# Attention two: scores as three rounded products, with the modulation pieces, the context pairs and the last output block rearranged around them

## The edit

- The scores of a head become six rounded products (three for each token tile). Queries and keys are split into high and low parts: ScalarE rounds (`round_q`, `q_out`), VectorE subtracts (`query_low`, `keys_low`), into tiles of `b_hi` and `b_lo`. GpSimd's copy of the query is dropped.
- The modulation pieces: the last 15 of `od_shift` stand in the first key block, two a step; its turn in the first half of the second key block; the first eight pieces of `od_scale` in that block's second half. So the last eight heads have one piece each instead of two.
- The context pairs are spread 2, 3, 3 over three query blocks, and the low parts of steps 5 and 6 move ahead of the rotation (`rope`) and into it.
- The last output block makes its last four steps tile by tile, and all four additions of the first tile stand ahead of those of the second.

```diff
-        k_T = view(R1, 4, 512)
+        k_hi = [b_hi[:, 4 * i + 2:4 * i + 4, :] for i in range(4)]
+        k_lo = [b_lo[:, 4 * i + 2:4 * i + 4, :] for i in range(4)]
...
-        CTX_PAIRS = ((0, 1, 2, 3), (4, 5, 6, 7))
+        CTX_PAIRS = ((0, 1), (2, 3, 4), (5, 6, 7))
...
-            def stage_q(h, par):
-                if not isinstance(h, int) or h >= 2:
-                    pool.wait_ge(scores, HEAD2 + h - 1)
-                nc.gpsimd.tensor_copy(q_stage2[:, par, :], q_T[:, span(h, 1), :].rearrange("p a t -> p (a t)")).then_inc(q_staged, 1)
-
-            def head_slots(i, slots):
-                for j in slots:
-                    stage_q(4 * i + j + 1, (j + 1) % 2)
-                    if j == 0:
-                        pool.wait_ge(pv_done, HEAD2 + 4 * i + 2)
-                        nc.gpsimd.tensor_copy(v_stage2, v_tok2[:, :, span(i * HD, HD)]).then_inc(v_staged, 1)
-                    for half in range(2):
-                        load_half("od_scale", "od", 1, 4 * i + j + 1, half)
-
-            pool.wait_ge(q_T_ready, 5)
-            stage_q(0, 0)
             first_loads("od_scale", "od", 1, "od_shift")
-            with pool.Fori(0, 3) as i:
-                head_slots(i, range(4))
-            head_slots(3, range(3))
+            load_mod("od_scale", "od", 1, 1, 5)
+            for h in range(15):
+                if h % 4 == 0:
+                    pool.wait_ge(pv_done, HEAD2 + h + 2)
+                    nc.gpsimd.tensor_copy(v_stage2, v_tok2[:, :, span(h // 4 * HD, HD)]).then_inc(v_staged, 1)
+                for piece in (range(10 + 2 * h, 12 + 2 * h) if h < 8 else range(h + 18, h + 19) if h < 14 else ()):
+                    load_half("od_scale", "od", 1, piece // 2, piece % 2)
             first_loads("od_gate", "od", 2, "od_scale")
             load_mod("od_gate", "od", 2, 1, KT)
...
                 act.wait_ge(q_tr, n + 1)
-                src = acc[1][:, :].rearrange("p (a n) -> p a n", a=2) if n == 5 else aux[:, 0:2, :]
-                dst = (q_T[:, FT * n:FT * (n + 1), :] if n < 4 else k_T[:, 2 * (n - 4):2 * (n - 4) + 2, :])
-                nc.scalar.activation(dst, src if n >= 4 else src.rearrange("p a (h t) -> p (a h) t", t=T),
-                                     ACT.Copy).then_inc(q_T_ready, 1)
+                if n < 4:
+                    nc.scalar.activation(q_T[:, FT * n:FT * (n + 1), :], aux[:, 0:2, :].rearrange("p a (h t) -> p (a h) t", t=T),
+                                         ACT.Copy).then_inc(q_T_ready, 1)
+                else:
+                    src = acc[1][:, :].rearrange("p (a n) -> p a n", a=2) if n == 5 else aux[:, 0:2, :]
+                    for a in range(2):
+                        e = nc.scalar.activation(k_hi[2 * n - 8 + a], src[:, a, :].rearrange("p (a t) -> p a t", a=2), ACT.Copy)
+                    e.then_inc(q_T_ready, 1)
+
+            def round_q(h, tile):
+
+                nc.scalar.activation(b_hi[:, span(tile, 1), :], q_T[:, span(h, 1), :], ACT.Copy).then_inc(q_rounded, 1)
...
+                split_hi(b + 1, (5, 6, 7))
+                ctx_pair(pairs[0])
                 split_hi(b + 2, (0, 1))
-                if n < 2:
+                ctx_pair(pairs[1])
+                split_hi(b + 2, [2])
+                if n:
                     ctx_pair(pairs[2])
-                split_hi(b + 2, [2])
-                if n < 2:
-                    ctx_pair(pairs[3])
                 split_hi(b + 2, [3])
...
                 if m == 1:
+                    round_q(0, 0)
+                    round_q(1, 1)
                     nc.scalar.activation(root_one[:], ones[:, 0:1], ACT.Exp)
...
                     e.then_inc(exp_done, 1)
+                    if not first or j >= 1:
+                        prob_copy(h - 1, 1)
+                    if j < 2 or not last:
+                        round_q(h + 2, 4 * (i + j // 2) + j % 2)
                     split_hi(ahead[0], [ahead[1]])
                     if first and j == 2:
                         q_out(5)
-                    if not first or j >= 1:
-                        prob_copy(h - 1, 1)
                     if j == 2 and not first:
                         z_round(i - 1)
                     split_hi(ahead[0], [ahead[1] + 1])
-            with act.Fori(2, 4) as i:
-                head_slots(i, True)
+            head_slots(2, True)
+            head_slots(3, True, last=True)
...
                 nc.vector.tensor_tensor(t2[:, :, :, 0:half], src[:, :, :, half:HD], sin[:, :, :, 0:half], ALU.mult)
+                if between:
+                    between()
                 link(nc.vector.tensor_tensor(t2[:, :, :, half:HD], src[:, :, :, 0:half], sin[:, :, :, half:HD], ALU.mult))
                 nc.vector.tensor_tensor(src, t1, t2, ALU.add).then_inc(q_roped, 1)
...
             split_lo(b + 1, (2, 3))
             for n in range(3):
                 b = BLOCK["evq"] + n
-                pairs = CTX_PAIRS[n] if n < 2 else ()
+                pairs = CTX_PAIRS[n]
                 dve.wait_ge(acc_free, 2 + ACC["evq"] + n + 1)
                 if n < 2:
                     head_norm(n, q_sb[n % 2].rearrange("p (h d) -> p h d", h=8), 0)
                     split_lo(b + 1, [4])
-                    if n == 0:
-                        ctx_scale(0)
-                rope(q_sb[n % 2].rearrange("p (t h d) -> p t h d", t=TT, h=FT), FT)
+                    ctx_scale(pairs[0])
+                    split_lo(b + 1, [5])
+                    rope(q_sb[n % 2].rearrange("p (t h d) -> p t h d", t=TT, h=FT), FT, between=lambda: split_lo(b + 1, [6]))
+                else:
+                    ctx_scale(pairs[0])
+                    rope(q_sb[n % 2].rearrange("p (t h d) -> p t h d", t=TT, h=FT), FT, between=lambda: split_lo(b + 1, [4]))
+                    split_lo(b + 1, (5, 6))
+                split_lo(b + 1, [7])
+                ctx_low(pairs[0])
+                ctx_scale(pairs[1])
+                split_lo(b + 2, (0, 1))
+                ctx_low(pairs[1])
+                if n:
+                    ctx_scale(pairs[2])
+                split_lo(b + 2, [2])
+                if n:
+                    ctx_low(pairs[2])
                 if n == 2:
-                    split_lo(b + 1, [4])
-                for i, (ahead, steps) in enumerate(((b + 1, [5]), (b + 1, [6, 7]), (b + 2, [0, 1]), (b + 2, [2]))):
-                    split_lo(ahead, steps)
-                    if n < 2:
-                        ctx_low(pairs[i])
-                        if pairs[i] < 7:
-                            ctx_scale(pairs[i] + 1)
-                    else:
-                        halves("od_shift", 16 + i, 1)
+                    halves("od_shift", 16, 1)
                 split_lo(b + 2, [3])
             dve.wait_ge(acc_free, 2 + ACC["evq"] + 4)
             rope(q_sb[1].rearrange("p (t h d) -> p t h d", t=TT, h=FT), FT)
-            each_ahead(BLOCK["evkv"], lambda i: halves("od_shift", 20 + i, 1))
+            each_ahead(BLOCK["evkv"], lambda i: halves("od_shift", 17 + 2 * i, 2 if i < 7 else 1))
             dve.wait_ge(acc_free, 2 + ACC["evkv"] + 2)
             head_norm(2, q_sb[0].rearrange("p (h d) -> p h d", h=8), 1)
             rope(q_sb[0][:, 0:512].rearrange("p (t h d) -> p t h d", t=TT, h=2), 2)
 
+            def keys_low(m):
+
+                dve.wait_ge(q_T_ready, 5 + m)
+                src = aux[:, 0:2, :] if m == 0 else acc[1][:, :].rearrange("p (a n) -> p a n", a=2)
+                for a in range(2):
+                    e = nc.vector.tensor_tensor(k_lo[2 * m + a], src[:, a, :].rearrange("p (a t) -> p a t", a=2),
+                                                k_hi[2 * m + a].bitcast(F32), ALU.subtract)
+                e.then_inc(k_low, 1)
+
+            def query_low(h, tile):
+
+                dve.wait_ge(q_rounded, h + 1)
+                nc.vector.tensor_tensor(b_lo[:, span(tile, 1), :], q_T[:, span(h, 1), :], b_hi[:, span(tile, 1), :].bitcast(F32),
+                                        ALU.subtract).then_inc(q_staged, 1)
+
             def last_keys_beside(i):
 
-                if i < 3:
-                    halves("od_shift", 28 + (i + 1 if i else 0), 1 if i else 2)
-                elif i < 7:
-                    turn_parts("od_shift", 0, 0, 3, raw_temp, i - 3, 1)
+                if i == 4:
+                    keys_low(0)
+                    query_low(0, 0)
+                    query_low(1, 1)
+                if i < 4:
+                    turn_parts("od_shift", 0, 0, 3, raw_temp, i, 1)
+                else:
+                    halves("od_scale", 2 * i - 8, 2)
...
@@ -1888,16 +1912,21 @@
                     for tt in range(TT):
                         nc.vector.tensor_scalar(prob2[:, p, tt, :], prob2[:, p, tt, :], soft[:, p, tt:tt + 1], None,
                                                 ALU.mult).then_inc(prob_ready, 1)
+                    if first and j == 2:
+                        keys_low(1)
                     split_lo(ahead[0], [ahead[1]])
```

(96 more changed lines are left out.)

## What the kernel has to compute

```python
def _modulation(cvec, w, b):
    m = jax.nn.silu(cvec) @ w + b
...
def _attention_layer(x, ctx, cos, sin, c, c_ctx, mod_w, mod_b, pre_g, post_g, w_in, q_norm, k_norm, sink, w_out, need_ctx_out):
    shift, scale, gate = _modulation(c, mod_w, mod_b)
    shift_c, scale_c, gate_c = _modulation(c_ctx, mod_w, mod_b)
    h = _rmsnorm(x, pre_g) * (1 + scale) + shift
    hc = _rmsnorm(ctx, pre_g) * (1 + scale_c) + shift_c
    proj = h @ w_in
    qA, qB = _split_q(proj[..., :Q_W])
    kA, vA, kB, vB = _split_kv(proj[..., Q_W:Q_W + KV_W])
    z = proj[..., Q_W + KV_W:]
    kA_c, vA_c, kB_c, vB_c = _split_kv(hc @ w_in[:, Q_W:Q_W + KV_W])
    ...
    outA = _dense_attention(qA, jnp.concatenate([kA, kA_c], axis=1), jnp.concatenate([vA, vA_c], axis=1))
    outB = _window_attention(_rope(qB, cos, sin), _rope(kB, cos, sin), vB, kB_c, vB_c, sink)
    y = jnp.concatenate([outA, outB], axis=-1) * jax.nn.silu(z)
    x = x + gate * _rmsnorm(y @ w_out, post_g)
```

## Baseline

| | |
|---|---|
| time, median of 3 runs | 1821.98 us (1821.2 to 1822.25) |
| the profiled execution: time, span | 1822.73 us, 1821.1 us |
| busy shares: TensorE, VectorE, ScalarE, GpSimd | 99%, 81%, 50%, 6% |
| chain that ended last: TensorE, VectorE, DMA | 94%, 3%, 1% |
| TensorE's waits for others, 1060 to 1450 us (attention two) | 2.3 us, 1.2 us and 0.7 us, one each |
| granted TensorE clock, 1080 to 1130 us; each later stretch to 1440 us | 0.97; 1.00 |
| VectorE busy in the head slots 1338 to 1378 us; 1378 to 1418 us | 33.41 of 40 us; 33.43 of 40 us |

### One profiled run, no edit

How to read it: one execution, slowest core, us unless ns; L and a number is a source line. 1 busy time by engine, 2 the same in 40 slices (tenths; PEclk the granted TensorE clock), 3 DMA queues, 4 the chain that set the end, 5 groups by cost and what they waited for, 6 DMA issues and landing times.

```text
span 1821.1 us, 26041 instructions
## 1 busy us (share of the span) xinstructions
PE 1797.9 (99%) x9838; PEld 1554.6 (85%) x9838; DVE 1472.1 (81%) x1712; ACT 903.2 (50%) x1176; POOL 112.5 (6%) x217
## 2 busy tenths in 40 slices
PE   8999999999999999999999999999999999999998
PEld 7899988788888888888888887888888888888986
DVE  6899998878888897889887888855788778897854
ACT  6444566555434433553354557523656546445453
POOL 0000000000000000000000000001111010001000
PEclk9999999999999999999999999999999999999999
DMA  8756447777786787778977866754665784878562
GB/s 324 257 176 197 153 159 297 257 243 265 256 291 227 257 292 233 245 259 291 247 250 270 316 229 208 234 182 153 218 215 199 277 291 136 278 242 284 189 228 96
DMA packets 191304, 429.02 MB, mean 236 GB/s; under 512 B 12512, under 2 KB 12896, under 8 KB 189792
## 3 DMA queue, kind: packets, MB, share of 16 engines
q1 hardware_dynamic: 158560, 323.74, 52.3%
q0 software_dynamic: 27648, 100.68, 16.6%
q10 hardware_dynamic: 4992, 3.16, 0.7%
HBM read 423.33 MB, written 4.21 MB: 235 GB/s over the span
## 4 chain that ended last, share of the span: by engine, by line
PE 94%; DVE 3%; ACT 1%; issue 1%; DMA 1%; DVEq 0%; SPq 0%; ACTq 0%; POOLq 0%
PE banks L2089 23%; PE banks L2134 14%; PE banks L2135 14%; PE banks L2136 14%; PE banks L2095 12%; PE banks L2080 4%; PE banks L2082 4%; PE banks L2081 4%; PE banks L2444 2%; PE banks L2460 2%; PE banks L2197 1%; PE banks L2435 1%; ACT w_hi L552 0%; DMA scratch<-in_x 0%; DVE w_lo L1157 0%
## 5 line engine op out<-in xcount | busy, mean ns | idle before, releaser
L552 ACT ACTIVATE w_hi<-raw 128x1024 fp32r<-128x1024 f32 x552 | 579.2, 1058 | 644.4 <-PE banks L2136 319.6
L1157 DVE TENSOR_TENSOR w_lo<-raw,w_hi 128x1024 fp32r<-128x1024 f32 x552 | 666.6, 1221 | 234.1 <-ACT w_hi L552 231.7
L2089 PE MATMUL banks<-a_pair,w_hi 128*128 128x512 f32 x1792 | 431.2, 391 | 1.6 <-DVE a_pair L1259 0.9
L2089 PEld LDWEIGHTS banks<-a_pair,w_hi 128*128 128x128 f32 x1792 | 328.3, 188 | 65.3 <-issue 2.1
L2134 PE MATMUL banks<-w_hi,b_hi 128*128 128x512 f32 x808 | 316.2, 391 | 0.2 <-DVE b_lo L1430 0.2
L2136 PE MATMUL banks<-w_hi,b_lo 128*128 128x512 f32 x808 | 314.5, 389 | 0.0
L1197 DVE SCALAR_TENSOR_TENSOR mod_sum<-mod_raw,silu_c,mod_sum 128x1024 f32<-128x1024 f32 x240 | 302.8, 1283 | 14.4 <-DMA mod_raw<-in_ev_mod_w 10.3
L2135 PE MATMUL banks<-w_lo,b_hi 128*128 128x512 f32 x808 | 314.4, 389 | 0.0
L2095 PEld LDWEIGHTS banks<-a_pair,w_lo 128*128 128x128 f32 x1792 | 230.2, 191 | 8.8
L2095 PE MATMUL banks<-a_pair,w_lo 128*128 128x256 f32 x1792 | 234.6, 283 | 0.0
L2134 PEld LDWEIGHTS banks<-w_hi,b_hi 128*128 128x128 f32 x808 | 151.7, 188 | 31.9 <-DVE b_lo L1430 0.6
(11 more groups left out here) (249 smaller groups left out, 1671.4 us busy)
## 6 DMA issues: line engine op xcount, KB each, us to landing
raw<-in_w_ff SPq DMA_DIRECT2D x128, 1024.0 KB, 6.6
mod_raw<-in_ev_mod_w POOLq DMA_DIRECT2D x96, 512.0 KB, 5.4
mod_raw<-in_od_mod_w POOLq DMA_DIRECT2D x96, 512.0 KB, 5.3
raw<-in_ev_w_in SPq DMA_DIRECT2D x40, 1024.0 KB, 5.5
raw<-in_w_in SPq DMA_DIRECT2D x39, 1024.0 KB, 5.2
raw<-in_od_w_in SPq DMA_DIRECT2D x32, 1024.0 KB, 6.3
raw<-in_w_out SPq DMA_DIRECT2D x16, 1024.0 KB, 6.4
raw<-in_ev_w_out SPq DMA_DIRECT2D x16, 1024.0 KB, 6.3
```

The lines of the kernel that those rows point to most:

```text
L552: nc.scalar.activation(w_hi[:, s % SLOTS], raw[:, s // 2, KPS * (s % 2):KPS * (s % 2) + KPS, :], ACT.Copy).then_inc(hi_ready, 1)
L1157: nc.vector.tensor_tensor(w_lo[:, s % SLOTS], raw[:, s // 2, KPS * (s % 2):KPS * (s % 2) + KPS, :], w_hi[:, s % SLOTS].bitcast(F32), ALU.s ...
L2089: e = nc.tensor.matmul(out[:, f, :], w_hi[:, s % SLOTS, t, P * f:P * (f + 1)], rows[:, :, KPS * s + t, :], start=s == 0 and t == 0, stop=F ...
```

## Forecast, written ahead of the run

TensorE, busy 99% of the span, was taken to bound the kernel. Gains of 5.4, 3.3 and 0.7 us less 1.2 us for VectorE's order made 8.2 us, so 1813.8 us, range 1809.5 to 1818.5 us.

## Timing with the edit

Change in run time: +0.20%.

| | before | after |
|---|---|---|
| time, median of 16 runs each | 1821.36 us | 1825.43 us |
| ratio to before, 95% interval | | 1.0020 [1.0013, 1.0027] |
| the profiled execution: time, span | 1822.73 us, 1821.1 us | 1825.56 us, 1823.9 us |

The change made the kernel slower by 0.2%, some 4 us. The profiled pair shows 2.8 us of it.

What follows compares the result with a forecast made beforehand.

Steps and rivals of the forecast that it cites:

- VectorE's order of work: Key blocks: two modulation pieces a step ask more of the two buffers, so loads are waited for; priced as a 1.2 us loss.
- the wait that was to go: TensorE's 2.29 us wait for a low part made after the rotation goes; with up to 1.5 us of clock, 3.3 us gained.
- the shorter end: End of kernel: one of five additions in a row (3.40 us) moves ahead of the last product, gaining 0.7 us.
- the 5.4 us from the rounded scores: Heads' scores: two float32 products (1.72 us) become six rounded ones (1.38 us), 0.34 us a head, 5.4 us for sixteen.
- Low parts are made about three steps ahead of their use, which hides most of this: Key blocks: a lead of three steps (16 us) hides most of VectorE's load waits from TensorE; 1.2 us of loss taken.
- the first heads' softmax may come late: First heads after the key blocks: softmax possibly delayed by VectorE's order of work, covered by the 1.2 us loss.
- The query's low parts replace a modulation piece in late heads and cost nothing there: Late heads, on VectorE: the query's low parts take a modulation piece's place, at no cost.
- the strongest way to a slower kernel: Eleven pairs of pieces each wait 2.46 us, 27 us against 16 us of lead; TensorE held 11 us, end near 1825 us.
- A chance of 0.06: Whole kernel: the forecast's chance that the change makes it slower by over 0.2%.

## Looking back

### Why the prediction was wrong

The forecast was 1813.8 us; the kernel took 1825.43 us against 1821.36 us before. The step that failed is the price that it set against its gains, 1.2 us for VectorE's order of work: it was 10.2 us. Of the gains, the wait that was to go and the shorter end came about; of the 5.4 us from the rounded scores only about 1.4 us did. The 10.2 us took up the 4.6 us gained ahead of head 0 and some 3 us gained elsewhere, and the profiled execution ends 2.8 us later than before.

The main cause: the change puts eight modulation pieces into the second half of the last key block, two for each of TensorE's steps of 5.44 us, into two buffers that are refilled only after use. VectorE waited 11.6 us for their loads, and head 0's row maximum, next in VectorE's order, started at 1268.37 us although the scores started at 1256.17 us. TensorE waited 8.41 us for head 0's probabilities, and then worked at half its clock for 4 to 5 us. The slot between the scores of head 1 and of head 2 took 20.34 us instead of 10.10 us. With the pieces taken out of the key block that slot took 9.57 us, with four in place of eight 12.32 us, and with eight of which six weren't loaded 13.16 us: that shows that the pieces did it. Of the 10.8 us between 20.34 and 9.57 us, the loads account for 7.2 us, and the place of the work ahead of the row maximum for the rest.

Point by point:

- A rounded score saves TensorE 0.34 us a head, 5.4 us for sixteen. The size was right: undisturbed slots went from 10.07 to 9.74 us. The sum was not: from head 2 to head 15 the lead grew by 1.1 us (132.09 to 131.00) and not by 4.3 us, while the first slot gained 0.3 us. From head 2 on TensorE waited in three places, 1.7 us in all, for a low part of VectorE (0.18), for ScalarE's gates (0.69) and once with no engine named (0.83); the rest of the missing 3.2 us was not traced. A float32 product of 512 columns held TensorE 0.86 us (half of 1.72 us) and a rounded one 0.23 us, near a fourth. The Trainium skill says so too, in "FP8 and Floating Point Precision", section "TensorE Precision Notes" (true float32 takes four passes).
- The low part ahead of the rotation takes 2.29 us of wait away, with the clock 3.3 us in all: right in kind and a little low. That wait is absent after, the granted clock between 1080 and 1130 us went from 0.97 to 1.00, and head 0's scores start 4.6 us earlier. With these parts and the denser `od_shift` and the reordered end alone, float32 scores kept, the kernel was 4.2 us faster than before (0.9977 [0.9967, 0.9987]).
- One addition fewer at the end, 0.7 us: right. From the start of the last square of the second tile to the end of the additions it was 5.24 us and is 4.39 us.
- "Low parts are made about three steps ahead of their use, which hides most of this": true of the weights' low parts, for which TensorE has no wait left between 1060 and 1450 us, although VectorE waited 18.2 us for loads among the 15 denser pieces of `od_shift`. It is not true of head 0's softmax. Its probabilities are wanted one head slot after its scores, about 7 us, and no step of lead stands between. The forecast named this ("the first heads' softmax may come late") and gave it 1.2 us without counting the pieces ahead of it.
- "The query's low parts replace a modulation piece in late heads and cost nothing there": it held (70.78 us before, 70.00 us after for the last seven slots), but only thanks to the pieces that were moved away. With two pieces left in each head they took 76.90 us, against 70.79 us with float32 scores and the same pieces. VectorE's turn from one late head to the next was 10.65 to 11.07 us there, longer than TensorE's work of 9.74 us and 0.7 to 0.8 us longer than the turns at that place before. In it stand the query's low part (0.42 us in most heads) and a wait of 0.46 us for a high part that ScalarE now makes after a copy and a rounding; that these two make up the difference is read from the rows and was not tried alone, nor was ScalarE's new order without the rounding.
- As the strongest way to a slower kernel the forecast named loads that outrun the lead of the low parts, in both key blocks, and 1825 us. That its time came out so close is luck. In the first key block VectorE's waits for loads held up nothing; in the second they held up a softmax, not a low part. A chance of 0.06 was too little all the same: in the kernel before, pieces at one a step had no wait for a load, and the wait of 2.46 us came right behind the one pair of pieces that its last key block has in a step.

So the rounded scores asked for room in the heads' work on VectorE, and the place found for the displaced pieces cost more than the scores saved. Neither place for the pieces made the change pay: in the key block 1.0020 [1.0013, 1.0027] of the time before, in the heads 1.0005 [0.9995, 1.0015], with four of the eight in each 1.0008 [0.9998, 1.0017].

### What to carry to other kernels

When work is taken off the busiest engine, write down the turn-round of the next engine for one period, with its waits: here, in the late heads, VectorE's turn was already about as long as TensorE's 10.07 us, so a lighter TensorE could not run ahead of it. Work moved into a gap of an engine that works in order delays all that stands behind it, and what counts is the first thing behind it that has no lead, here a softmax that is wanted 7 us after its scores: 11.6 us of waits for loads ahead of it cost 7 us, while 18.2 us of such waits ahead of low parts with three steps of lead cost nothing. And two buffers that are refilled only after use bound the rate of pieces: at one piece a step there was no wait for a load, at two a step there was one at each of the eight pieces ahead of head 0.

### What the runs showed of the hardware that was not expected

TensorE's granted clock during and after the long wait of the changed kernel, by stretches (us, busy time and instructions of TensorE, of its weight loads, of VectorE, ScalarE and GpSimd, then the clock, DMA share, GB/s):

```profile
1266.00:1268.00 2.00, 0.00 (x0) 0.00 (x0) 0.83 (x1) 0.00 (x0) 0.53 (x1) 1.00 1.04 392
1268.00:1270.00 2.00, 0.00 (x0) 0.00 (x0) 1.97 (x3) 0.00 (x0) 0.91 (x2) 0.50 0.99 393
...
1276.00:1278.00 2.00, 2.00 (x11) 2.00 (x11) 2.00 (x2) 0.00 (x0) 0.53 (x1) 0.50 0.29 41
1278.00:1280.00 2.00, 2.00 (x18) 2.00 (x17) 1.55 (x3) 0.38 (x1) 0.53 (x1) 0.94 0.94 340
```

The clock fell from 2.4 to 1.2 GHz within the wait and came back 4.8 us after TensorE went on at 1273.31 us; until then products of 256 columns came 0.21 us apart instead of 0.12 us. Half of those 4.8 us is 2.4 us; with the 8.41 us of wait it makes the 10.8 us by which the slot was longer than without the early pieces. Shorter waits, 0.81 us with four early pieces and 1.65 us with six pieces not loaded, left the granted clock at 1.00, while the 2.29 us wait of the kernel before had been followed by 0.50 too (1116 to 1119 us). The other surprise, in the kernel with the pieces back in the heads, was that a wait of TensorE put down to "issue" ended with a copy on ScalarE in each of the two places looked at: the name of a releaser is to be held against the other engines' timelines before it is believed.
